# Output projection and experts in one block, with three of four token tiles routed ahead

## The diff under test

The two blocks become one, without the barrier; the experts' tiles are placed over those that the leaving stage has done with. The order on VectorE, TensorE, ScalarE and the transfer queue is written anew. The three first tiles are routed while the fourth is normalized and turned; the first weights are loaded as soon as the output products are done. The router's products read 128 columns (four k-slices of the router's weights, of which the first 32 columns count) in place of 32. The gates by expert are turned after expert 0's first layer. The slots (place, assign_slots) are made between expert 0's low weight parts.

```diff
@@ leaving stage, transfer queue, router products
+            def store_rows(t):
+                sp.wait_ge(made.sem, 2 * t + 2)
+                sp.dma_start(after["rows"][:, t, :], h[:, t, :]).then_inc(c.rows_stored.sem, 16)
+
+            def store_sums(t):
+                sp.wait_ge(kept.sem, t + 1)
+                sp.dma_start(after["sums"][:, t, :], c.x[:, t, :]).then_inc(c.sums_stored.sem, 16)
+
+            store_rows(0)
+            store_rows(1)
+            store_sums(0)
+            store_rows(2)
+            store_sums(1)
+            return store_rows, store_sums
...
+        def logits(t):
+            pe.wait_ge(router_in.sem, 16 * len(after["loads"]))
+            pe.wait_ge(after["padded"].sem, 1)
+            pe.wait_ge(h_lo.sem, 2 * t + 2)
+            for k in range(DT):
+                last = nc.tensor.matmul(c.banks[:, 7 if t == TT - 1 else 6, tile(t)], after["hT"][:, k, tile(t)],
+                                        after["router"][:, k:k + 4, :].rearrange("p k e -> p (k e)"), start=(k == 0), stop=(k == DT - 1))
+            if t >= TT - 2:
+                last.then_inc(after["scored"].sem, 1)
+
@@ leaving stage, VectorE
             make_h(t)
-            if t >= 1:
+            if t >= 1 and (entering or t < TT - 1):
                 keep_x(t - 1)
+        if not entering:
+            return centre_x, scale_x
@@ experts, transfer queue
+                store_rows, store_sums = leave["sync"](sp)
+                sp.wait_ge(ids_made.sem, 1)
+                sp.wait_ge(leave["products"].sem, 2 * TT)
                 for k in range(2):
                     load_expert_chunk(c, A, sp, 0, k, first_place(k))
                 sp.wait_ge(no_pairs_made.sem, 1)
...
                 for k in range(2, RAW):
                     load_expert_chunk(c, A, sp, 0, k, first_place(k))
                 bias_1(0)
+                store_rows(TT - 1)
+                store_sums(TT - 2)
+                store_sums(TT - 1)
@@ experts, TensorE: ranks, first rows
-                def count_members():
-
-                    pe.wait_ge(members.sem, 1)
+                def count_members(blocks):
+
+                    pe.wait_ge(ids_made.sem, 1)
+                    pe.wait_ge(members.sem, 1 if blocks.start == 0 else 2)
                     rows = member[:].rearrange("p t e -> p (t e)")
-                    pe.wait_ge(c.pool_ready.sem, c.pool_ready.at(1))
-                    nc.tensor.matmul(c.banks[:, 1, 0:(TT + 1) * E], c.upper_strict[:], rows, start=True, stop=False)
-                    for b in range(1, TT + 1):
-                        last = nc.tensor.matmul(c.banks[:, 1, b * E:(TT + 1) * E], c.ones[:], rows[:, 0:(TT + 1 - b) * E],
-                                                start=False, stop=(b == TT))
+                    bank = c.banks[:, 3 if blocks.start == 0 else 2, :]
+                    cols = slice(blocks.start * E, blocks.stop * E)
+                    last = nc.tensor.matmul(bank[:, cols], c.upper_strict[:], rows[:, cols], start=True, stop=False)
+                    for b in range(1, blocks.stop):
+                        first = max(b, blocks.start)
+                        last = nc.tensor.matmul(bank[:, first * E:blocks.stop * E], c.ones[:], rows[:, (first - b) * E:(blocks.stop - b) * E],
+                                                start=False, stop=(b == blocks.stop - 1))
...
-                count_members()
+                score = leave["tensor"](pe)
+                score(TT - 1)
+                count_members(slice(0, TT - 1))
+                pe.wait_ge(own_hot.sem, 1)
+                first_rows(0, first_bank, range(TT - 1), range(0, DT // 2))
+                count_members(slice(TT - 1, TT + 1))
+                first_rows(0, first_bank, range(TT - 1), range(DT // 2, DT))
+                pe.wait_ge(own_hot.sem, 2)
+                first_rows(0, first_bank, range(TT - 1, TT), range(0, DT // 2))
+                first_rows(0, first_bank, range(TT - 1, TT), range(DT // 2, DT))
+
+                pe.sem_inc(y_taken.sem, 1)
+                pe.wait_ge(c.pool_ready.sem, c.pool_ready.at(1))
+                first_layer(0, 0, False)
                 turn_gates()
-                first_rows(0, turned_bank)
-
-                pe.sem_inc(y_taken.sem, 1)
-                first_layer(0, 0, False)
+                pe.wait_ge(own_hot.sem, 3)
+                first_rows(1, second_bank, range(TT), range(0, DT // 2))
+                first_rows(1, second_bank, range(TT), range(DT // 2, DT))
                 pe.wait_ge(gates_copied.sem, 1)
-                first_rows(1, second_bank)
                 pe.wait_ge(u_ready.sem, 2)
                 turn(first_u, turned_u)
@@ experts, VectorE: placing the slots
+                def assign_slots():
+
                     for k in range(TOPK):
-                        last = v.tensor_tensor(hot[:, :, k, :], hot[:, :, k, :], rank[:], ALU.mult)
+                        last = v.tensor_tensor(hot[:, :, k, :], hot[:, :, k, :], over[:], ALU.mult)
                     c.dve(dve, last)
                     c.dve(dve, v.tensor_reduce(dest[:], hot, AX.X, ALU.add))
                     v.tensor_copy(slots[:], dest[:]).then_inc(slots_ready.sem, 1)
@@ experts, VectorE: the order
-                route()
-                weigh()
-                own_rows()
+                centre_x, scale_x = leave["vector"](dve)
+                route(range(0, TT - 1))
+                centre_x(TT - 2)
+                take_ranks(range(0, TT - 1), 1)
+                own_rows(0, range(0, TT - 1))
+                route(range(TT - 1, TT))
+                scale_x(TT - 2)
+                take_ranks(range(TT - 1, TT), 2)
+                own_rows(0, range(TT - 1, TT))
+                centre_x(TT - 1)
+                scale_x(TT - 1)
+                count_blocks()
+                low_first_rows(0, first_bank, 0)
+                low_first_rows(0, first_bank, 1)
+                low(0, 0, first_place(0))
+                low(1, 1, first_place(1))
+                low(2, 2, first_place(2))
                 place()
-                low(0, 0, first_place(0))
-                low_first_rows(0, turned_bank, 0)
-                low(1, 1, first_place(1))
-                low_first_rows(0, turned_bank, 1)
-                for k in range(2, 7):
-                    low(k, k, first_place(k))
+                low(3, 3, first_place(3))
+                low(4, 4, first_place(4))
+                gate_values()
+                assign_slots()
+                low(5, 5, first_place(5))
+                low(6, 6, first_place(6))
                 linear(0, 0, 0)
                 low(7, 7, first_place(7))
-                dve.wait_ge(c.rows_stored.sem, 16 * TT)
+                dve.wait_ge(c.sums_stored.sem, 16 * TT)
+                own_rows(1, range(TT))
+                gates_by_expert()
                 product(0, 0, False, first_u)
                 s0 = first_chunk(1)
                 for k in range(3):
@@ experts, ScalarE
-                act.wait_ge(maxima.sem, 1)
-                for t in range(TT):
-                    last = nc.scalar.activation(gates[:, t, :], top[:, t, 0:TOPK], ACT.Exp, bias=neg[:, t:t + 1],
-                                                accum_out=total[:, t:t + 1])
-                last.then_inc(exps.sem, 1)
-                act.wait_ge(gates_turned.sem, 1)
-                nc.scalar.activation(gates_T[:], c.banks[:, 7, 0:P], ACT.Copy).then_inc(gates_copied.sem, 1)
-                for k in range(8):
+                def exponents(tiles):
+
+                    act.wait_ge(maxima.sem, 2 if tiles.start else 1)
+                    for t in tiles:
+                        last = nc.scalar.activation(gates[:, t, :], top[:, t, 0:TOPK], ACT.Exp, bias=neg[:, t:t + 1],
+                                                    accum_out=total[:, t:t + 1])
+                    last.then_inc(exps.sem, 1)
+
+                leave["scalar"](act)
+                act.wait_ge(ids_made.sem, 1)
+                exponents(range(0, TT - 1))
+                act.wait_ge(scored.sem, 2)
+                high(0, 0, landed(0, 0), False, first_place(0))
+                exponents(range(TT - 1, TT))
+                high(1, 1, landed(1, 0), False, first_place(1))
+                high_first_rows(0, first_bank, 0)
+                high_first_rows(0, first_bank, 1)
+                for k in range(2, 8):
+                    if k == 3:
+                        act.wait_ge(leave["kept"].sem, TT)
                     high(k, k, landed(k, 0), k >= SPLIT, first_place(k))
-                    if k in (1, 2):
-                        high_first_rows(0, turned_bank, k - 1)
                 silu(0, 0, False)
                 s0 = first_chunk(1)
                 for k in range(3):
                     high(k, s0 + k, landed(k, 1), True)
                 silu(0, 1, False)
+                act.wait_ge(gates_turned.sem, 1)
```

(324 more changed lines are left out.)

517 lines of the change are left out of this document (129 added, 388 removed).

## The program it belongs to

```python
mix = y @ w_o                                              # 512 tokens x 1024
x = layer_norm(DEEPNORM_ALPHA * x + (1.0 + gt1) * mix, ln1_g, ln1_b)
h = x * (1.0 + sc2) + sh2                                  # 512 x 1024, float32
logits = h @ router_w + router_b                           # 32 experts
top, idx = lax.top_k(logits, 4); gates = softmax(top)
ffn = sum(gates[k] * expert[idx[k]](h) for k in range(4))  # two layers with swiglu and biases
x = layer_norm(DEEPNORM_ALPHA * x + (1.0 + gt2) * ffn, ln2_g, ln2_b)
```

## Where the time went without the edit

| what | before |
|---|---|
| time, median of 3 (lowest to highest) | 1919.31 us (1918.33 to 1921.16) |
| the profiled execution's own time | 1918.26 us |
| its span | 1916.6 us |
| busy PE, DVE, ACT, POOL | 1847.2, 1612.7, 1144.0, 324.2 us |
| mean DMA rate over the span | 274 GB/s |

### One profiled run, no edit

One profiled execution on the slowest core, in us unless ns is written; L12 is line 12 of the kernel. 1 busy time (PEld: TensorE's weight loads), 2 busy tenths in 40 slices (PEclk: granted clock), 3 DMA queues, 4 the chain that ended last, 5 costly groups with the idle time before them and its releaser, 6 DMA issues.

```text
span 1916.6 us, 27482 instructions
## 1 busy us (share of the span) xinstructions
PE 1847.2 (96%) x9514; PEld 1501.7 (78%) x9514; DVE 1612.7 (84%) x1737; ACT 1144.0 (60%) x1147; POOL 324.2 (17%) x338
## 2 busy tenths in 40 slices
PE   7999999999999997999999999999999999999996
PEld 6877777876677976888888888888888888888884
DVE  6877677954568588899999999999999999999996
ACT  4423354334464323677777777777777777777773
POOL 2101110020263612411111111111111111111110
PEclk9999999999999998999999999999999999999999
DMA  8545444042001336999999999999999999999994
GB/s 241 164 147 186 154 166 179 23 117 60 1 4 47 97 135 238 312 354 393 394 398 388 399 397 385 394 386 388 394 382 397 392 386 387 399 386 392 381 378 138
DMA packets 176818, 525.12 MB, mean 274 GB/s; under 512 B 30754, under 2 KB 48242, under 8 KB 176754
## 3 DMA queue, kind: packets, MB, share of 16 engines
q1 hardware_dynamic: 152722, 457.48, 62.6%
q0 software_dynamic: 21952, 66.78, 12.0%
q10 hardware_dynamic: 2080, 0.01, 0.1%
HBM read 499.08 MB, written 25.15 MB: 274 GB/s over the span
## 4 chain that ended last, share of the span: by engine, by line
PE 59%; DVE 1%; DMA 1%; SPq 0%; issue 0%; POOL 0%; POOLq 0%; DVEq 0%
PE banks L3779 55%; PE banks L3767 3%; DMA bias_rows<-bias_parts 1%; PE banks L3773 1%; PE banks L3847 0%; DVE expert_weights L4127 0%; DVE x_tokens L4123 0%; PE banks L3868 0%; SPq L3536 0%; SPq L3638 0%; DVE x_tokens L4134 0%; PE banks L3905 0%; DVE h_mix L4149 0%; DVE less_mean L4125 0%; DVE inverse_root L4133 0%
## 5 line engine op out<-in xcount | busy, mean ns | idle before, releaser
L3918 DVE TENSOR_TENSOR weights_lo<-expert_weights,weights_hi 128x2048 fp32r<-128x2048 f32 x384 | 877.1, 2288 | 67.3 <-ACT weights_hi L4165 64.2
L4165 ACT ACTIVATE weights_hi<-expert_weights 128x2048 fp32r<-128x2048 f32 x384 | 738.9, 1926 | 267.1 <-PE banks L3779 266.4
L3779 PE MATMUL banks<-weights_hi,rows_hi 128*128 128x512 f32 x1024 | 319.6, 393 | 0.0
L3779 PE MATMUL banks<-weights_hi,rows_lo 128*128 128x512 f32 x1024 | 315.9, 390 | 0.0
L3779 PE MATMUL banks<-weights_lo,rows_hi 128*128 128x512 f32 x1024 | 274.6, 390 | 0.0
L3779 PEld LDWEIGHTS banks<-weights_hi,rows_hi 128*128 128x128 f32 x1024 | 190.0, 188 | 45.1 <-issue 7.3
L3779 PEld LDWEIGHTS banks<-weights_hi,rows_lo 128*128 128x128 f32 x1024 | 192.5, 188 | 40.6
L3779 PEld LDWEIGHTS banks<-weights_lo,rows_hi 128*128 128x128 f32 x1024 | 192.8, 188 | 40.2
L3779 PE MATMUL banks<-weights_hi,u_hi 128*128 128x512 f32 x512 | 161.0, 396 | 0.0
L3779 PE MATMUL banks<-weights_hi,u_lo 128*128 128x512 f32 x512 | 157.9, 390 | 0.0
L3779 PE MATMUL banks<-weights_lo,u_hi 128*128 128x512 f32 x512 | 136.9, 389 | 0.0
(11 more groups left out here) (623 smaller groups left out, 2623.8 us busy)
## 6 DMA issues: line engine op xcount, KB each, us to landing
expert_weights<-in_exp_w SPq DMA_DIRECT2D x384, 1024.0 KB, 10.4
enter_rows<-in_ada_w POOLq DMA_DIRECT2D x24, 1024.0 KB, 6.6
w_in_landing<-in_w_in SPq DMA_DIRECT2D x16, 384.0 KB, 3.5
second_landing<-in_w_in SPq DMA_DIRECT2D x12, 512.0 KB, 3.7
x_tokens<-in_x SPq DMA_DIRECT2D x8, 512.0 KB, 6.5
w_in_landing<-in_w_in SPq DMA_DIRECT2D x8, 512.0 KB, 3.7
rwkv_room<-in_w_o SPq DMA_DIRECT2D x8, 512.0 KB, 7.1
w_in_landing<-in_w_in SPq DMA_DIRECT2D x12, 256.0 KB, 4.8
```

The costliest lines, as they stand in the source:

```text
L3779: last = nc.tensor.matmul(c.banks[:, bank + n, :], left[:, 2 * q + kk, :], right[:, q, kk * FF + n * 512:kk * FF + (n + 1) * 512], start=s ...
L3918: nc.vector.tensor_tensor(w_lo[:, ch % SPLIT, :], c.raw[:, ch % RAW if place is None else place, :], w_hi[:, ch % SPLIT, :], ALU.subtract) ...
L4165: nc.scalar.activation(w_hi[:, ch % SPLIT, :], c.raw[:, ch % RAW if place is None else place, :], ACT.Copy).then_inc(hi_ready.sem, 1)
```

## On the chip

Change in run time: +0.62%.

The changed kernel takes 1933.66 us (median of 4 runs, 1930.73 to 1935.22) against 1918.84 us (median of 4, 1918.33 to 1921.16). These medians lie 14.8 us apart. The recorded ratio is 1.0062, with a 95% interval of 1.0039 to 1.0085: slower by 0.62%, which on 1918.84 is 11.9 us (7.5 to 16.3), and the 14.8 lie within that. The profiled execution took 1933.04 us with a span of 1931.2 us, 14.6 us over the 1916.6 us of the profile before.

A forecast was written before the change was run, and what follows sets the result against it. Only the passage into the first two experts could move the end; late slots put the rows at 818.4 plus 2 to 3 us, about 821 against 815.36, +6 us. Predicted 1925 us, range 1915 to 1931.

The forecast's parts named there:

- expert 0's first layer would start near 750: Weights asked for about 12 us sooner and three tiles routed beside the fourth: expert zero's first layer near 750 instead of 759.9.
- expert 1's bias near 789.5: Expert one's bias products, paced by VectorE's new order, come near 789.5 against 792.53: about 3 us earlier, not 10.
- the passage: From the output projection into the first two experts, the only part that can move the end.
- the slots would be ready at 765.6: Five weight subtractions, gate values and placing ahead of the slots: 750.1 + 5 x 2.2 + 4.5 gives 765.6, against 753.77.
- TensorE would want the rows near 812.5: At the turning of the third block's gathered rows, TensorE is ready near 812.5; the turning was at 815.36 before.
- The 3 us of lead: Expert one's bias products, and so its first layer, about 3 us earlier than before.
- the rows would land at about 821: Third block's rows: 52.8 us after the slots, 818.4 at best, plus 2 to 3 us; TensorE waits until about 821.
- 2 to 3 us more: GpSimd's scatter steps take 2.23 us with VectorE busy, 0.96 us where it pauses; VectorE pauses less, adding 2 to 3 us.
- the wait would cost some clock: After waiting for the third block's rows, TensorE resumes at a lowered clock for a moment; no size given.
- the time would be 1915 us if the slots came early enough for the rows: Strongest way to the other side: rows land by 812.5, the first layer's 3 us or a little more remain; 1915 us.
- +6 us: Turning of the third block's rows after TensorE's wait until about 821, against 815.36; nothing later gives it back.

## Looking back

### Why the prediction was right, and where its size was off

The cause of the measured outcome is that the rows of the third block come too late, because the slots are placed 12.3 us later on VectorE. The slots say where each token's row belongs. GpSimd scatters them into a table in 16 steps, fetches the block's part of it, and gathers the rows from DRAM; TensorE has to turn these rows before it goes on. TensorE waits 12.6 us for them in the changed kernel and did not wait for them before. With the placing alone moved back ahead of the first expert's low weight parts, the rest of the change kept, the kernel took 0.9981 of the time before (0.9968 to 0.9994); with only the second half of the placing moved late in the old kernel, it took 1.0061 (1.0038 to 1.0084), much as the full change did (1.0062).

- That expert 0's first layer would start near 750 and expert 1's bias near 789.5, since VectorE then holds the passage: 750.92 and 789.37, 0.1 us after VectorE ended the low part of expert 1's rows. Right.
- That the slots would be ready at 765.6: 766.10. Right.
- That TensorE would want the rows near 812.5: it did at 814.8. The 3 us of lead were taken as kept through expert 1's first layer, and this step failed. TensorE had been busy 1.94 us of the 7 us ahead of that layer, the granted clock in its first 7 us was 0.58, and it took 24.8 us instead of 22.2. A lead of 0.6 us was left. As the rows came later still, this did not move the end.
- That the rows would land at about 821, 52.8 us after the slots as before and 2 to 3 us more because the scatter steps run slower beside a busier VectorE: this is the term that was mis-sized. They landed at 827.34, and the stretch from the slots to the rows had grown by 8.7 us. The reason given for the term failed too. The scatter as a whole got 2.2 us shorter: of its last eight steps seven took 0.96 or 0.97 us each. The slowing came mostly in the one step that issues the gather: 7.30 us for 1.17, as it fell on three subtractions that ran on VectorE without a gap. With those pulled apart by 0.27 and 0.42 us that step took 1.23 us and TensorE's wait fell from 12.6 to 7.4 us. Another 2.9 us came in the landing of the rows, with what cause no run shows, and 1.9 us in the two transfers ahead of the gather.
- That the wait would cost some clock: it did, but the sum gave this no time. The turning of the rows and the layer behind it took 1.1 and 1.4 us more, at a granted clock of 0.54 over the first 6 us.
- That the time would be 1915 us if the slots came early enough for the rows: with the placing moved early the ratio of 0.9981 is 1915.2 us on 1918.84 (1912.7 to 1917.7). Right in direction; of the 3 us, 1.5 were left at the turning of the rows.
- In sum +6 us was forecast; the profiles lie 14.6 us apart, 12.0 of it the later turning and 2.5 the clock behind it, and the ratio makes 11.9 us (7.5 to 16.3). The direction and the path were right, and the size was about half. The stated range ended at 1931 us; the median of 1933.66 lies above it, and 1.0062 times 1918.84, 1930.7 us, just within.

The gather's step took 7.30 us beside three of VectorE's subtractions of weights, and a scatter step beside an idle VectorE 0.97 us. The Trainium skill ("SBUF — State Buffer", section "SBUF: two separate sides") states that VectorE and GpSimd share one pair of ports, which the instruction that starts first holds for its whole length, and that a VectorE operation with two inputs in SBUF shuts out a GpSimd operation that reads SBUF. The trace agrees in part: those subtractions have both inputs in SBUF, and the long steps ended within 0.9 us of one's end; but the 7.30 us step outlasted three instructions, not one.

### What to carry to other kernels

Before work is moved ahead on the bounding engine, ask which other chain starts from what it pushes back. Here a 4.5 us group of small VectorE operations, which makes the slots, was the head of a 53 us chain through GpSimd and DRAM, whose rows came 8.8 us before TensorE took them. Put behind five weight subtractions it came 12.3 us later, and the matrix work that started 9 us sooner could not pay for it. With the same group placed ahead of these subtractions, the merged kernel took 0.9981 of the time before. Place the head of the longest chain first, and the work of the busy engine behind it. Look also at what a single indirect transfer on the path will meet: in two kernels it was held 5.8 and 7.3 us by a run of VectorE subtractions without gaps.

### What the runs showed of the hardware that was not expected

- A GpSimd step can be held not by one VectorE instruction but by a whole run of them: 7.67 and 7.30 us beside three subtractions of 2.2 us each, 5.48 us beside two; these steps ended 0.84 to 0.89 us after the last subtraction. But it is not always so. In the kernel before, three subtractions ran from 778.82 to 785.56, and two steps of 2.07 and 1.90 us ended within them. With the slots placed early, seven ran without a gap, and six steps of 1.82 to 2.23 us each ended within that run, each 0.8 to 1.0 us after one subtraction's end (that run is shown below). So a run without gaps is not enough to hold a step. What lets a step in between is not shown.
- From the end of the gather's step to the instruction that waits for its rows it took 5.5 and 5.6 us when the gather was issued near 800 us, and 8.3 to 8.5 us when it was issued between 810 and 814 us, with the transfer engines' busy share at 0.96 or more during the landing in all of these kernels. So that share doesn't tell the two apart.

VectorE's run of seven subtractions, with the slots placed early:

```profile
754.26 15.50 DVE L3998 TENSOR_TENSOR weights_lo<-expert_weights,weights_hi 128x2048 fp32r<-128x2048 f32 x7
```
